# Token sums of the feed-forward stages on GpSimd in place of VectorE

## The edit

The four token sums and their four low parts leave VectorE's program and stand in GpSimd's, after the two powers of the stage's norm. GpSimd waits for all four input blocks of the stage (`xg_ready`), forms S3, S1, S2 and S4, and then takes each low part when ScalarE has written its high part. The operations, types, shapes (128x512 each) and buffers are the same, and so are the counts of the semaphores that ScalarE and TensorE wait on. What remains on VectorE keeps its order.

```diff
             nc.gpsimd.memset(idle_in, 1.0).then_inc(idle_ready, 1)
             nc.gpsimd.memset(half_neg[:], -0.5).then_inc(const_ready, 1)
             pool.wait_ge(const_ready, 1)
+
+            def token_sums(n, f):
+
+                pool.wait_ge(xg_ready, BANKS * (n + 1))
+                nc.gpsimd.tensor_tensor(token_sum(S3), token_sum(0), token_sum(1), ALU.subtract).then_inc(token_sums_ready, 1)
+                nc.gpsimd.tensor_tensor(token_sum(S1), token_sum(1), token_sum(3), ALU.add).then_inc(token_sums_ready, 1)
+                pool.wait_ge(token_sums_ready, BANKS * f + 2)
+                nc.gpsimd.tensor_tensor(token_sum(S2), token_sum(S1), token_sum(0), ALU.subtract).then_inc(token_sums_ready, 1)
+                pool.wait_ge(token_sums_ready, BANKS * f + 3)
+                nc.gpsimd.tensor_tensor(token_sum(S4), token_sum(2), token_sum(S2), ALU.subtract).then_inc(token_sums_ready, 1)
+                for i, which in enumerate((S3, S1, S2, S4)):
+                    pool.wait_ge(token_hi_ready, BANKS * f + i + 1)
+                    value, low, high = token_sum(which), wide_r[:, which * HALF_D:(which + 1) * HALF_D], token_hi(which)
+                    if which in (S1, S2):
+                        value, low = halves(value), halves(low)
+                    nc.gpsimd.tensor_tensor(low, value, high.bitcast(F32), ALU.subtract).then_inc(token_lo_ready, 1)
+
             for n in range(NORMS - 1):
                 pool.wait_ge(mean_ready, n + 1)
                 nc.gpsimd.tensor_tensor(r_col[:, 0:1], mean[:, 0:1], half_neg[:, 0:1], ALU.pow)
                 nc.gpsimd.tensor_tensor(r_col[:, 1:2], mean[:, 1:2], half_neg[:, 1:2], ALU.pow).then_inc(r_col_ready, 1)
+                if n % 3 != 1:
+                    token_sums(n, n // 3 * 2 + n % 3 // 2)
                 if n == 3 * KINDS.index(DIFF) + 1:
                     pool.wait_ge(ovar_ready, PAIRS)
                     nc.gpsimd.tensor_tensor(r_apart[:, 0:1], mean_apart[:, 0:1], half_neg[:, 0:1], ALU.pow)
...
                                             m_hi[:, u % 2 * 2:u % 2 * 2 + 2, :].bitcast(F32),
                                             ALU.subtract).then_inc(h_split, 1)
 
-                def early_token_sums():
-
-                    nc.vector.tensor_tensor(token_sum(S3), token_sum(0), token_sum(1), ALU.subtract).then_inc(token_sums_ready, 1)
-                    nc.vector.tensor_tensor(token_sum(S1), token_sum(1), token_sum(3), ALU.add).then_inc(token_sums_ready, 1)
-
-                def late_token_sums():
-                    dve.wait_ge(token_sums_ready, BANKS * f + 2)
-                    nc.vector.tensor_tensor(token_sum(S2), token_sum(S1), token_sum(0), ALU.subtract).then_inc(token_sums_ready, 1)
-                    dve.wait_ge(token_sums_ready, BANKS * f + 3)
-                    nc.vector.tensor_tensor(token_sum(S4), token_sum(2), token_sum(S2), ALU.subtract).then_inc(token_sums_ready, 1)
-
                 if n == 0:
                     norm_mean(0)
-                    early_token_sums()
                 split_to(c0 + 2)
                 if n:
                     norm_mean(n)
                 split_to(c0 + (4 if n else 3))
-
-                def token_sums_lo(parts):
-                    for i in parts:
-                        which = (S3, S1, S2, S4)[i]
-                        dve.wait_ge(token_hi_ready, BANKS * f + i + 1)
-                        value, low, high = token_sum(which), wide_r[:, which * HALF_D:(which + 1) * HALF_D], token_hi(which)
-                        if which in (S1, S2):
-                            value, low = halves(value), halves(low)
-                        nc.vector.tensor_tensor(low, value, high.bitcast(F32), ALU.subtract).then_inc(token_lo_ready, 1)
 
                 def gated(s, tb):
                     dve.wait_ge(silu_ready, (f * len(PLAIN) + PLAIN.index(s)) * TB + tb + 1)
...
                         dve.wait_ge(r_col_ready, n + 1)
                         gated(0, 0)
                         gated(0, 1)
-                        if n:
-                            early_token_sums()
-                        late_token_sums()
                         split_to(c0 + 5)
                         return
                     if s == UNITS - 1:
...
                         return
                     q = c0 + FFN_ORDER.index(("b11", s + 1))
                     if s == 1:
-                        token_sums_lo((0, 1))
                         hidden_lo(0)
-                        token_sums_lo((2,))
                         form("t1", q)
                     else:
                         form("t1", q)
...
                     if s == SEVEN[0]:
                         hidden_lo(s - 1)
                     split_to(q + 5)
-                    if s == SEVEN[0]:
-                        token_sums_lo((3,))
                     summed(1, first_part, 4, 0)
                     split_to(q + 6)
                     hidden_of(s, 1, first_part, 0)
```

## The computation

```python
D_MODEL, SEQ, DEPTH, D_FF = 1024, 256, 4, 2816          # all float32

def rms_norm(x, g):
    return x * lax.rsqrt(jnp.mean(x * x, axis=-1, keepdims=True) + 1e-6) * g

def swiglu(x, w_gate, w_up, w_down):
    return (jax.nn.silu(x @ w_gate) * (x @ w_up)) @ w_down

for i in range(DEPTH):
    x = x + 0.5 * swiglu(rms_norm(x, norm_g[i, 0]), ffn_w_gate[i, 0], ffn_w_up[i, 0], ffn_w_down[i, 0])
    q, k, v = jnp.split(rms_norm(x, norm_g[i, 1]) @ w_qkv[i], 3, axis=-1)
    # i % 3: stick-breaking, differential or forgetting attention
    ...
    x = x + mix @ w_o[i]
    x = x + 0.5 * swiglu(rms_norm(x, norm_g[i, 2]), ffn_w_gate[i, 1], ffn_w_up[i, 1], ffn_w_down[i, 1])
return rms_norm(x, final_g)
```

## Where the time went without the edit

| what | value |
|---|---|
| time, median of 3 runs | 1889.07 us |
| span of the profiled execution | 1886.6 us |
| TensorE matmul busy | 1873.3 us, 99% |
| VectorE busy | 1531.9 us, 81% |
| ScalarE busy | 1074.2 us, 57% |
| GpSimd busy | 19.9 us, 1% |
| chain that ended last | PE 90%, DVE 7%, ACT 2%, issue 1% |
| VectorE busy from 1720 to 1745 us (25 us) | 24.97 us |
| TensorE busy in the same 25 us | 25.00 us |
| granted TensorE clock | full in every slice |

### One profiled run, no edit

How to read it: one execution, slowest core, us unless ns; L and a number is a source line. 1 busy time by engine, 2 the same in 40 slices (tenths; PEclk the granted TensorE clock), 3 DMA queues, 4 the chain that set the end, 5 groups by cost and what they waited for, 6 DMA issues and landing times.

```text
span 1886.6 us, 22455 instructions
## 1 busy us (share of the span) xinstructions
PE 1873.3 (99%) x9364; PEld 1585.2 (84%) x9364; DVE 1531.9 (81%) x1311; ACT 1074.2 (57%) x1108; POOL 19.9 (1%) x34
## 2 busy tenths in 40 slices
PE   9999999999999999999999999999999999999998
PEld 8888998888888898788888888988888888998886
DVE  7987568987898778898789875689879987569985
ACT  6655555656565544565556554465556654556653
POOL 0000000000000000100000000000000000000000
PEclk9999999999999999999999999999999999999999
DMA  6557343456254643445625454434473545533542
GB/s 249 201 231 267 135 157 134 201 201 243 94 225 197 245 157 112 156 201 201 252 103 225 197 226 158 178 112 201 201 267 126 225 197 188 184 129 137 228 196 87
DMA packets 50052, 350.13 MB, mean 186 GB/s; under 512 B 6168, under 2 KB 6432, under 8 KB 7968
## 3 DMA queue, kind: packets, MB, share of 16 engines
q1 hardware_dynamic: 49360, 346.54, 47.5%
q10 hardware_dynamic: 592, 2.17, 0.3%
HBM read 347.63 MB, written 1.06 MB: 185 GB/s over the span
## 4 chain that ended last, share of the span: by engine, by line
PE 90%; DVE 7%; ACT 2%; issue 1%; POOL 0%; POOLq 0%; ACTq 0%; DVEq 0%
PE work L1261 18%; PE work L1263 18%; PE work L1262 18%; PE acc L1261 10%; PE acc L1263 10%; PE acc L1262 10%; DVE w_lo L756 3%; PE work L1419 1%; PE acc L1305 1%; PE work L1463 1%; PE work L1597 1%; ACT w_hi L465 1%; PE work L1563 0%; PE work L1341 0%; PE work L1567 0%
## 5 line engine op out<-in xcount | busy, mean ns | idle before, releaser
L756 DVE TENSOR_TENSOR w_lo<-raw,w_hi 128x2048 fp32r<-128x2048 f32 x327 | 741.4, 2283 | 33.5 <-ACT w_hi L465 33.4
L465 ACT ACTIVATE w_hi<-raw 128x2048 fp32r<-128x2048 f32 x327 | 613.9, 1909 | 83.2 <-DVE raw L776 64.2
L1261 PE MATMUL work<-w_hi,xg 128*128 128x512 f32 x1040 | 409.6, 394 | 1.0 <-DVE xg L1186 1.0
L1263 PE MATMUL work<-w_hi,xg 128*128 128x512 f32 x1040 | 405.5, 390 | 0.0
L1262 PE MATMUL work<-w_lo,xg 128*128 128x512 f32 x1040 | 405.0, 389 | 0.0
L1261 PE MATMUL acc<-w_hi,m_hi 128*128 128x512 f32 x824 | 325.5, 395 | 0.2
L1263 PE MATMUL acc<-w_hi,m_lo 128*128 128x512 f32 x824 | 321.2, 390 | 0.0
L1262 PE MATMUL acc<-w_lo,m_hi 128*128 128x512 f32 x824 | 320.7, 389 | 0.0
L1263 PEld LDWEIGHTS work<-w_hi,xg 128*128 128x128 f32 x1040 | 195.2, 188 | 41.1
L1261 PEld LDWEIGHTS work<-w_hi,xg 128*128 128x128 f32 x1040 | 195.3, 188 | 40.4 <-issue 1.2
L1262 PEld LDWEIGHTS work<-w_lo,xg 128*128 128x128 f32 x1040 | 195.4, 188 | 38.9
(11 more groups left out here) (200 smaller groups left out, 2169.5 us busy)
## 6 DMA issues: line engine op xcount, KB each, us to landing
raw<-stream_dram SPq DMA_DIRECT2D x303, 1024.0 KB, 5.0
extra<-stream_dram SPq DMA_DIRECT2D x24, 1024.0 KB, 6.9
x<-x_dram SPq DMA_DIRECT2D x2, 512.0 KB, 7.8
raw<-stream_dram ACTq DMA_DIRECT2D x2, 512.0 KB, 7.5
scratch<-cum_rows ACTq DMA_DIRECT2D x1, 1024.0 KB, 5.9
cst<-consts_dram SPq DMA_DIRECT2D x1, 832.0 KB, 6.4
out_dram<-x SPq DMA_DIRECT2D x3, 256.0 KB, 2.4
final_gain<-final_gain_dram SPq DMA_DIRECT2D x1, 512.0 KB, 6.9
```

The lines of the kernel that those rows point to most:

```text
L465: nc.scalar.activation(w_hi[:, c % RING, :], raw_at(place), ACT.Copy).then_inc(hi_ready, 1)
L756: nc.vector.tensor_tensor(w_lo[:, c % RING, :], raw_at(place), w_hi[:, c % RING, :].bitcast(F32), ALU.subtract).then_inc(lo_ready, 1)
L1261: nc.tensor.matmul(dst, a_hi, b_hi, start=start, stop=False, skip_group_check=skip)
L1263: return nc.tensor.matmul(dst, a_lo, b_hi, start=False, stop=stop, skip_group_check=skip)
```

## A guess before measuring

TensorE was taken to bound the kernel, with VectorE only about 1.3 us ahead at a stage's first pair. Six stages at 2.3 us and two at 3.6 us gave 21 us, taken as 18: 1907 us, 8 in 10 between 1895 and 1922.

## Timing with the edit

The kernel now needs 0.96% more time.

The changed kernel takes 1907.15 us, the median of 4 runs (1906.51 to 1907.32), against 1888.96 us for the kernel before on the same chip (4 runs, 1888.81 to 1890.01). The ratio is 1.0096, 95% interval 1.0084 to 1.0108: 18 us slower. The forecast was 1907 us.

A forecast was written before the change was run, and what follows sets the result against it.

The forecast's parts named there:

- TensorE bounds the kernel, and VectorE only just keeps ahead of it at a stage's first pair: Feed-forward stage's first pair: TensorE busy 1873.3 of 1886.6 us; VectorE works without a gap, some 1.3 us ahead.
- The relief of VectorE without the mutual hold-up: Strongest other side: engines hardly collide, VectorE is 5 us ahead in each stage, TensorE's few waits vanish, giving 1886 us.
- The slack of 1.3 us: First pair of a feed-forward stage: first weight sum's low part ends some 1.3 us before the products using it begin.
- Two one-column powers of GpSimd that took 2.53 and 2.23 us in the kernel before, in place of 0.55 us, show turns on one port: Beside VectorE's weight low parts: GpSimd and VectorE operations reading two SBUF tensors alternate on one port, whole instructions at a time.
- A GpSimd operation of 512 columns takes 1.15 us, by estimate: Each moved operation on GpSimd: the fixed 0.55 us and VectorE's 0.6 us, 1.15 us.
- Six of the eight hold VectorE up, for 7 us in a stage, against the 5 us saved: Per stage, eight would cost VectorE 9.2 us; about two fall where it waits or reads PSUM, leaving 7 against 5 saved.
- The sums end 3.5 us later, and with all that stands behind them the pair's first low part is delayed by 3.6 us: Through ScalarE's high parts, first hidden low part and weight sums, first low part about 3.6 us late, 2.3 beyond slack.
- Six stages lose 2.3 us and two lose 3.6 us, 21 us, taken as 18 us: Whole kernel: six stages lose 2.3 us each, two without slack 3.6 us each, 21 us; 18 taken.
- some turns may fall better: Reason given for taking 18 us in place of 21 us as the loss over the eight stages.

## Review

### Why the prediction was right in its number, and not in all its parts

**Main cause.** GpSimd and VectorE hold each other up, whole operations at a time, when a GpSimd operation reads SBUF while VectorE runs an operation with two SBUF inputs. Eight useless 128x512 subtractions a stage, added on GpSimd to the kernel before, made it 37 us slower (1925.98 us, one run), up to 8 us of it through a lower granted clock of TensorE after its waits. Fills of like length at the same place, which read nothing, cost nothing (1889.07 us, ratio 1.0000, 0.9990 to 1.0010), and with such fills in place of the moved arithmetic the changed kernel took 1887.24 us and not 1907.15 us. That it is the reading, and not another trait of the arithmetic, no run shows by itself; it fits all of them.

**TensorE bounds the kernel, and VectorE only just keeps ahead of it at a stage's first pair.** Right. The relief of VectorE without the mutual hold-up is worth about 2 us: with fills in place of the moved arithmetic the kernel took 1887.24 us against 1889.21 us (ratio 0.9990, 0.9980 to 0.9999). In its trace TensorE's wait at the first pair of the kernel is gone (0.68 us before), and the one after differential attention has fallen from 1.40 to 0.83 us. The slack of 1.3 us is right too (1.5 us from the end of the low part to the product, of which the handover takes 0.15 us): in the last stage a first low part that came 3.38 us late delayed TensorE's first product by 2.04 us. What the sum left out is what follows: the stage lost 2.70 us, since TensorE paused twice more, for 0.6 us in all, where it had not before.

**Two one-column powers of GpSimd that took 2.53 and 2.23 us in the kernel before, in place of 0.55 us, show turns on one port.** Right, and on both sides. In the changed kernel GpSimd's 128x512 operations last 3.2 to 3.4 us beside 128x2048 operations of VectorE and 1.30 us beside none; VectorE's weight sums at the first pair of the last stage last 2.85, 3.38 and 3.26 us in place of 2.28. Operations of VectorE that read one operand from PSUM kept their 0.69 us. The Trainium skill, SBUF — State Buffer, "Who interferes with whom", says that a VectorE instruction with two SBUF inputs contends with a GpSimd instruction that reads SBUF, and not with one that only writes it. The added subtractions and fills agree with both halves of that sentence: 37 us against none.

**A GpSimd operation of 512 columns takes 1.15 us, by estimate.** It takes 1.30 us alone, and holds VectorE up for 1.1 us at most. The Trainium skill, GPSIMD Engine Reference, "3.1 Elementwise — side-by-side cycle accounting", gives a two-input operation on GpSimd as 1.96 times as long as on VectorE at 2048 columns; at 512 columns the traces show 1.30 us against 0.68 us, a ratio of 1.9.

**Six of the eight hold VectorE up, for 7 us in a stage, against the 5 us saved.** This term was too large. VectorE's 128x2048 operations grew by 32.5 us in all, 4 us a stage, against 43.7 us of work taken away, 5.5 us a stage by the records and about 5 us with their overlap counted once; VectorE as a whole is busy for 5.4 us less than before. So VectorE had less to do, not more, and what turned this into a loss is where the two lie. The saving comes ahead of the wait for the first hidden part, and in stages after attention that wait swallows most of it: 3.70 us in the last stage, behind four sums that took 11.3 us in place of 2.7 us, three of them held up for 2 us each. The cost comes behind it: three low parts on GpSimd stretch the three weight sums by 2.6 us, straight ahead of the low part that TensorE needs.

**The sums end 3.5 us later, and with all that stands behind them the pair's first low part is delayed by 3.6 us.** Both numbers are right for the last stage: its sums end 12.4 us after its first power, where it was 8.9 us, and the low part is 3.38 us late. But of the 3.38 us only 1.34 come through the late sums, by which the first hidden low part was late; the other 2.0 us are the stretched weight sums, 2.6 us, less the 0.6 us of one token low part that VectorE no longer does there. The wait is worth something all the same: with ScalarE's high part of the first hidden block put ahead of its last two for the token sums, the kernel took 1902.38 us, 4.8 us less than the 1907.15 us. And the late sums are an effect of the hold-ups: with fills, VectorE stood idle still longer before its hidden low parts (91.1 us against 84.0 us), and nothing was lost.

**Six stages lose 2.3 us and two lose 3.6 us, 21 us, taken as 18 us.** The total is right, 18.7 us in the trace, but partly by luck: the 3 us taken off the 21 were no worked-out term, and the parts aren't the forecast's. The first stage and the one after differential attention lost 4.46 and 3.91 us. In them TensorE's first product came about 3.3 and 3.0 us late, and after the waits the granted TensorE clock was at its lower level (0.50 of full speed) for about 3.5 us, in which eight products came 0.43 us apart in place of 0.23 us, 1.6 us a stage. Later pauses of 0.6 us that these two stages had before the change fell away in return. The prediction has no term for either. Three others after attention 2.6 to 2.7 us, and the three that follow a feed-forward stage only 0.8 us. In those last three VectorE idles between its first operations, most of the sums run alone at 1.3 us, they end no later than before (8.4 us after the first power in the one looked at, against 8.7), and the wait before the first hidden part is short; what remains is the stretch of the weight sums. The "some turns may fall better" of the prediction points this way, without having named the stages. That the time came within 0.2 us of the forecast owes much to errors that cancel.

**Half of the change is not half of a gain.** With the sums alone on GpSimd the kernel took 1895.07 us (ratio 1.0032, 1.0020 to 1.0044), with the low parts alone 1899.38 us (1.0056, 1.0039 to 1.0073). The two losses, about 6 and 10 us, nearly add up to the 18 us of both; in neither did TensorE's granted clock fall. The low parts cost more, as they run straight beside the weight sums.

### What to carry to other kernels

Before elementwise work goes to GpSimd, look at what VectorE does in the same microseconds: if it runs operations with two SBUF inputs back to back, each GpSimd operation that reads SBUF is paid for by both engines, here up to 1.1 us on VectorE for 0.6 us saved, and GpSimd's operation itself takes 3.2 to 3.4 us in place of 1.3 us. A small operation in the trace that is far longer than its own kind elsewhere, as two one-column powers were here, shows the collision before anything is moved. GpSimd work that only writes SBUF, and VectorE work that reads an operand from PSUM, ran side by side at full speed.

A busy time that falls says little: VectorE's fell by 5.4 us while the kernel lost 18 us, because the relief lay ahead of a wait and the new hold-ups lay behind it. And where TensorE is the engine that bounds the kernel, look at its granted clock after each new wait: in two stages here the clock's fall cost 1.6 us on top of the wait, of which 0.6 us came back in pauses that fell away.

### What the runs showed that was not expected

- GpSimd and VectorE took turns in both directions, also in a long row: eight 128x512 subtractions of GpSimd took 16.45 us beside VectorE, about 2.1 us each, against 1.3 us alone.
- In that row the hold-up of VectorE by one such operation was 0.7 to 0.85 us in most cases, beside 128x2048 and 128x512 operations alike. In the changed kernel, and with the token sums alone on GpSimd, it was up to 1.1 us, again at either width. What makes the difference is open.
- Three 128x512 fills on GpSimd, 1.7 us with their waits, left VectorE's operations at their length wherever they stood, although they are longer than the operation of 1.3 us that they replace.
- TensorE's granted clock fell to its lower level in two stages of the changed kernel, after two waits of 0.79 and 1.93 us and two of 1.66 and 1.63 us, and not in the other three stages after attention, each with one wait of 1.63 us.
